# The entry of an expert layer: logits from x ahead of the normalised features, ranks by pairwise comparison, tokens gathered pair by pair

## The chip, the cores and the metric

The kernel runs on one core of a Trainium2 chip. The metric is the device time of one execution in microseconds; the time before is the median of three runs. TensorE is called PE here, VectorE DVE, ScalarE ACT, GpSimd POOL and SyncE SP, as in the profile.

## The reference

One step of a two-layer network on 128 context tokens and 128 latent tokens (D = 1024). Layer 0 is attention beside a short convolution and then a dense SwiGLU; layer 1 is a Conformer convolution and then a top-2-of-8 expert SwiGLU. The change touches only the entry of that last sub-layer:

```python
xp = xp + m_ctx[2] * op                                    # residual of the convolution
hp = _modulate(_rms(xp, norm_ffn[l]), m_ctx[3], m_ctx[4])  # x * rstd * gain * (1 + scale) + shift
logits = (t @ router).astype(jnp.float32)                  # t = hp and hs, 256 tokens, 8 experts
top_v, top_i = lax.top_k(logits, TOP_K)
w = jax.nn.softmax(top_v, axis=-1)
for e in range(N_EXPERTS):
    out = out + gates[:, e:e + 1].astype(t.dtype) * _swiglu(t, w_gu[e], w_down[e])
```

## The kernel before, in words

**Layout and stream.** Features lie along the partitions: `xT` and `hid` are [128, 8 blocks, 256 tokens]; the first 128 tokens are context, the last 128 latent. All weights come as pieces of 1 MB (128 x 2048 float32) from SP's queue into a ring of 7 slots (`raw`). ACT copies a piece, rounded, into a ring of 6 (`high`, lines 576, 834, 886), DVE subtracts it to the rest (`low`, lines 987, 1482, 1594), and PE makes three products of each pair of operands (lines 1729 to 1731, 1735 to 1737). A slot of either ring is free when PE has used its piece (`piece_used`, for `raw` also `direct_used`). An expert has 42 pieces in the order a0 b0 a1 b1 a2 b2 d0 a3 b3 d1 ...: a and b are the two halves of the gate/up weights of 256 columns, d the down weights. Nothing is scheduled at run time: each engine has its program written out by hand, runs it in order, and waits for counts of semaphores.

**The entry before (lines 484 to 861 for POOL and ACT, 1485 to 1705 for DVE, 2161 to 2271 for PE).** PE ends the last convolution product, `chunk(("pw2", 1, 1), ...)`. DVE adds it to `xT` two feature blocks at a time (`residual`, line 1132, four pairs p0 to p3), ACT squares each pair (`square_pair`, 587), DVE adds the squares up (1108, 1113), PE sums them over the partitions (`norm_sum`, 1789), DVE makes a mean of that (997), POOL the inverse root (483), PE spreads it over the partitions (`broadcast`, 1811, bank 7). Then for each pair DVE multiplies (`scaled`, 1008) and applies scale and shift to the context half (`modulate_context`, 1045), ACT to the latent half (`modulate_latents`, 597).

The logits come from the finished features: 8 matmuls against the router's columns with 256 moving columns each (2174), a copy by ACT (844), two transposes (2180). DVE finds the largest value, its first index, masks it and does that again (1511 to 1515, twice), and so has the mask M of the two chosen experts (1527). PE counts slots with five small matmuls (2202 to 2206), DVE makes positions (1532, 1533) and the one-hot matrices `pick` of the first two experts (`pick_pair`, 1583); ACT rounds them to `pickR` (860). Meanwhile PE has transposed the tokens, a tile of 128 tokens at a time (2185), into banks 0 to 3; ACT and DVE split them into `tokH` (847) and `tokL` (1520). The gather of a pair of experts is 32 matmuls (2244), high part in groups of two blocks and then low part; ACT copies each of the eight groups to `hidH`/`hidL` (867). The rows of x are transposed (`x_transposed`, 2194) and copied by ACT to `xrow` (946) for the output. `spare` (1819) are matmuls whose result nobody reads. `gate_up_first` waits for all eight copies, then the experts' products begin. After that ACT goes on with piece b1, the second `xrow` copy, an exponential, a2, the first silu, b2; DVE with b1, a2, `up`, b2, the small operations of `gate_values` (1539 to 1557), d0 and the next `up` (1599).

Of the kernel before, what the change touches and what calls it, by code (L numbers as in the profile page):

```python
# [162 lines left out]
def build(nc, t, outs):  # L163
    ctx = ExitStack()
    with ctx:
# [32 lines left out]
        pick = sb("pick", [P, TILES, 2 * P], where=ph)  # L198
# [45 lines left out]
        lgT = sb("lgT", [EXPERTS, TOK])  # L244
# [100 lines left out]
        def conv_tiles(u):  # L345

            return max(UC * u, DVE_TILES) - DVE_TILES, UC * (u + 1) - DVE_TILES

# [127 lines left out]
        def _(pool):  # L476
# [62 lines left out]
            pool.wait_ge(S("tok_T"), TILES)  # L539
            pool.wait_ge(S("logits"), 1)  # L540
# [21 lines left out]
        def _(a):  # L562
# [285 lines left out]

            def experts(first, split, passes):
                ge = passes * EXPERTS  # L850

                def picked(e):

                    a.wait_ge(S("pick_ready"), e + (ge + 1))
                    a.activation(pickR[:, :, 0:P], pick[:, :, 0:P], ACT.Copy).then_inc(S("pickR_ready"), 1)

                def pair_picked(q):

                    a.wait_ge(S("pick_ready"), 2 * q + 2)
                    a.activation(pickR[:, :, :], pick[:, :, :], ACT.Copy).then_inc(S("pickR_ready"), 2)  # L860
# [46 lines left out]
                def body(e, last):  # L907
                    for u in range(1, UNITS_E):
# [7 lines left out]
                        if u == 7 and not last and passes:  # L916
                            picked(e + 1)
                        if u == 7 and not last and not passes and e % 2:
                            pair_picked((e + 1) // 2)
# [24 lines left out]
                def row_out(tt):  # L944
                    a.wait_ge(S("x_T"), tt + 1)
                    st.mark(a.activation(xrow[:, tt, :], cat(bank[:, 4:6, :]), ACT.Copy), "x_row")

                if passes:
                    parts(0, 0, LEAD)
                    picked(0)  # L950
# [30 lines left out]
        def _(v):  # L981
# [515 lines left out]
            LG, M1, EQ, MASK1, LG2, MASK2, G, M, BACK, POS = range(10)  # L1497
# [6 lines left out]
            logits = bank[:, 7, 0:TILES * EXPERTS].rearrange("p (t e) -> p t e", t=TILES)  # L1504
            iota_back = r(BACK)[:, 0].unsqueeze(1).to_broadcast([P, TILES, EXPERTS])
            st.do(v.tensor_scalar(r(BACK)[:, 0], const[:, C_IOTA:C_IOTA + EXPERTS], -float(EXPERTS), None, ALU.add),
                  "route_part")

            def first_of_max(src, c_max, c_idx, out):

                st.do(v.tensor_reduce(small[:, c_max:c_max + TILES], src, AX, ALU.max), "route_part")
# [209 lines left out]
        def _(pe):  # L1721
# [490 lines left out]
            def experts(first, split, passes):  # L2212
# [85 lines left out]
                def body(e, last_expert):  # L2298
                    for u in range(1, UNITS_E):
# [8 lines left out]
                        if u == 3 and (last_expert or passes):  # L2308
                            for tt in range(TILES):
                                last = pe.transpose(bank[:, 6, tt * P:(tt + 1) * P], pick[:, tt, half(e):half(e) + P], ident)  # L2310
# [162 lines left out]
```

## Time and profile before

| | |
|---|---|
| median of three runs | 1479.55 us (1478.33 to 1483.22) |
| the profiled execution's own time | 1477.6 us |
| its span in the trace | 1475.8 us |
| granted PE clock, mean over the span | 0.996 |
| last convolution product starts | 483.52 us |
| first expert product starts | 507.54 us |

All times of the trace are us from the start of the span. In a timeline a row is a run of like instructions: start, time from its first start to its last end, engine, line, operation, output <- inputs, count, and in brackets the idle time ahead of it with what ended it. One call of a float32 matmul is two records on PE, a transpose or a float32r matmul is one. PE's busy time counts overlapping matmuls from issue to end, so on a stream of them the distance from start to start is what one costs.

### The profile page before, as it was taken

To read this page: it belongs to the slowest core of one execution; us is meant where nothing else is said; L and a number is where in the kernel's file an instruction comes from. 1 tells how busy PE (TensorE), PEld (TensorE's weight loads), DVE (VectorE), ACT (ScalarE), POOL (GpSimd) and SP (SyncE) were. 2 spreads that over 40 slices of the span, in tenths; PEclk is the share of its full clock that TensorE was granted. 3 is DMA by queue.
4 is the path that set the end of the run, shared out by engine and by line. 5 is a ranking of instruction groups with operands and counts; after the bars stand their busy time and mean duration, and the time that the engine had idled before them with its cause. 6 is when DMAs were issued, how large, how long until landed. Compare 5 with 4: busy or idle time off the path is not lost.

```text
span 1475.8 us, 20341 instructions
## 1 busy us (share of the span) xinstructions
PE 1437.4 (97%) x8408; PEld 1209.7 (82%) x8408; DVE 1143.3 (77%) x1077; ACT 935.1 (63%) x888; POOL 58.1 (4%) x61
## 2 busy tenths in 40 slices
PE   6999999999989999999999999999999999999997
PEld 5778899998968778888888888888888888888885
DVE  3565744445876699889879889878988987988997
ACT  2454643333414677777777777787777777777773
POOL 0210011000011100000000000000000000000010
PEclk9999999999999999999999999999999999999999
DMA  9867776756895499999989999989999998999993
GB/s 374 297 242 271 264 235 228 229 175 217 286 290 209 153 356 373 372 393 373 376 350 375 373 385 377 376 336 388 374 372 395 373 373 352 374 373 388 391 409 132
DMA packets 103571, 478.95 MB, mean 325 GB/s; under 512 B 8556, under 2 KB 39420, under 8 KB 54320
## 3 DMA queue, kind: packets, MB, share of 16 engines
q1 hardware_dynamic: 99696, 465.86, 83.4%
q0 software_dynamic: 3200, 10.98, 2.4%
q8 instruction: 69, 1.13, 0.3%
q10 hardware_dynamic: 576, 0.73, 0.2%
q14 instruction: 30, 0.25, 0.0%
HBM read 471.91 MB, written 5.63 MB: 324 GB/s over the span
## 4 chain that ended last, share of the span: by engine, by line
PE 86%; DVE 6%; DMA 4%; ACT 2%; issue 1%; POOL 0%; ACTq 0%; DVEq 0%; POOLq 0%
PE bank L1731 20%; PE bank L1729 20%; PE bank L1730 20%; PE bank L1735 5%; PE bank L1737 5%; PE bank L1736 5%; DVE low L1594 2%; PE bank L2279 2%; DMA raw<-w_in 1%; PE bank L1772 1%; PE bank L2067 1%; PE bank L2068 1%; PE bank L2069 1%; PE bank L2113 1%; PE bank L1789 1%
## 5 line engine op out<-in xcount | busy, mean ns | idle before, releaser
L1594 DVE TENSOR_TENSOR low<-raw,high 128x2048 fp32r<-128x2048 f32 x333 | 749.7, 2288 | 107.0 <-ACT high L886 105.6
L886 ACT ACTIVATE high<-raw 128x2048 fp32r<-128x2048 f32 x333 | 631.9, 1922 | 103.5 <-DMA raw<-moe 101.5
L1729 PE MATMUL bank<-high,hidH 128*128 128x512 f32 x896 | 349.5, 390 | 0.0
L1731 PE MATMUL bank<-high,hidL 128*128 128x512 f32 x896 | 349.1, 390 | 0.0
L1730 PE MATMUL bank<-low,hidH 128*128 128x512 f32 x896 | 348.6, 389 | 0.0
L1735 PE MATMUL bank<-hidH,high 128*128 128x256 f32 x736 | 211.5, 287 | 3.1 <-DVE hidL L1051 1.3
L1736 PE MATMUL bank<-hidL,high 128*128 128x256 f32 x736 | 208.1, 283 | 0.0
L1737 PE MATMUL bank<-hidH,low 128*128 128x256 f32 x736 | 208.1, 283 | 0.0
L1731 PEld LDWEIGHTS bank<-high,hidL 128*128 128x128 f32 x896 | 168.2, 188 | 35.0
L1729 PEld LDWEIGHTS bank<-high,hidH 128*128 128x128 f32 x896 | 168.2, 188 | 34.7
L1730 PEld LDWEIGHTS bank<-low,hidH 128*128 128x128 f32 x896 | 168.2, 188 | 34.6
L987 DVE TENSOR_TENSOR low<-raw,high 128x2048 fp32r<-128x2048 f32 (+2 forms) x59 | 134.5, 2289 | 75.0 <-ACT high L576 74.9
L1729 PE MATMUL bank<-high,upH 128*128 128x512 f32 (+1 forms) x462 | 188.7, 408 | 0.2 <-DVE upL L1189 0.2
L1731 PE MATMUL bank<-high,upL 128*128 128x512 f32 (+1 forms) x462 | 180.6, 391 | 0.0
L1730 PE MATMUL bank<-low,upH 128*128 128x512 f32 (+1 forms) x462 | 180.3, 390 | 0.0
L576 ACT ACTIVATE high<-raw 128x2048 fp32r<-128x2048 f32 (+2 forms) x59 | 110.6, 1888 | 91.0 <-DMA raw<-ffn_gu 44.9
L1735 PEld LDWEIGHTS bank<-hidH,high 128*128 128x128 f32 x736 | 140.9, 191 | 19.8 <-issue 15.3
L1736 PEld LDWEIGHTS bank<-hidL,high 128*128 128x128 f32 x736 | 141.0, 192 | 0.0
L1737 PEld LDWEIGHTS bank<-hidH,low 128*128 128x128 f32 x736 | 141.0, 192 | 0.0
L890 ACT ACTIVATE eact<-bank 128x256 f32<-128x256 f32 x112 | 42.8, 382 | 121.8 <-PE bank L1731 121.7
L1731 PEld LDWEIGHTS bank<-high,upL 128*128 128x128 f32 x462 | 86.7, 188 | 18.3
L1729 PEld LDWEIGHTS bank<-high,upH 128*128 128x128 f32 x462 | 86.8, 188 | 16.8 <-issue 1.2
(249 smaller groups left out, 1207.8 us busy)
## 6 DMA issues: line engine op xcount, KB each, us to landing
raw<-moe SPq DMA_DIRECT2D x336, 1024.0 KB, 5.2
raw<-ada_w SPq DMA_DIRECT2D x40, 1024.0 KB, 6.1
raw<-ffn_gu SPq DMA_DIRECT2D x44, 512.0 KB, 5.1
raw<-ffn_down SPq DMA_DIRECT2D x11, 1024.0 KB, 5.4
raw<-ada_first SPq DMA_DIRECT2D x8, 1024.0 KB, 14.9
raw<-w_in SPq DMA_DIRECT2D x8, 1024.0 KB, 8.7
raw<-conv_pw SPq DMA_DIRECT2D x16, 512.0 KB, 5.0
raw<-w_o SPq DMA_DIRECT2D x4, 1024.0 KB, 6.2
```

The source lines that it names most:

```text
L576: a.activation(high[:, n % SPLITS, 0:w], raw[:, m % RAWS, 0:w], ACT.Copy).then_inc(S("high_ready"), 1)
L886: a.activation(high[:, m % SPLITS, :], raw[:, n % RAWS, :], ACT.Copy).then_inc(S("high_ready"), 1)
L890: a.activation(eact[:, u % 2, :], bank[:, u % 2, 0:UNIT], ACT.Silu).then_inc(S("e_silu"), 1)
L987: v.tensor_tensor(low[:, STREAM[SPLIT[n]] % RAWS, 0:w], raw[:, STREAM[SPLIT[n]] % RAWS, 0:w], high[:, n % SPLITS, 0:w].bitcast(F32), ALU.s ...
L1594: v.tensor_tensor(low[:, n % RAWS, :], raw[:, n % RAWS, :], high[:, m % SPLITS, :].bitcast(F32), ALU.subtract).then_inc(S("low_ready"), 1)
L1729: pe.matmul(out, xh, wh, start=start, stop=False)
L1730: pe.matmul(out, xh, wl, start=False, stop=False)
L1731: return pe.matmul(out, xl, wh, start=False, stop=stop)
L1735: pe.matmul(out, wh, hidH[:, kk, :], start=start, stop=False)
L1736: pe.matmul(out, wh, hidL[:, kk, :], start=False, stop=False)
L1737: return pe.matmul(out, wl, hidH[:, kk, :], start=False, stop=stop)
L2279: last = pe.transpose(bank[:, 2 + u % 2, c * P:(c + 1) * P], eact[:, u % 2, c * P:(c + 1) * P], ident)
```

## The change

The logits are computed from `xT` itself. DVE multiplies the router's columns by gain and scale (`wr`, one copy for each tile), and adds up shift times router (`shift_w`), which one matmul spreads over the partitions (`shift_lg`). PE multiplies each pair of blocks of `xT` by `wr` as soon as its residual is done, in 16 calls with 8 moving columns; DVE then multiplies by the inverse root and adds the shift. Ranks come from all pairs of logits: an expert's count is the number of experts that beat it (`above`, `level`, `lower`), M is count < 2. The modulation of the features goes on between and behind these steps, by pairs; tokens are transposed, split and gathered by pairs of blocks too, and in the first gather high and low groups alternate. `gate_up(0, 0)` waits for its slots by pairs. The first expert's b0 is split between the second and third pair of the residual, a1 is rounded ahead of the modulation and its low part made behind the routing. `pick` is gone: DVE writes `pickR` itself. Most `spare` matmuls are gone. The top values for the softmax are made behind the gather (`top2_values`).

```diff
@@ POOL
-            pool.wait_ge(S("tok_T"), TILES)
-            pool.wait_ge(S("logits"), 1)
+            pool.wait_ge(S("tok_T"), 4)
             st.mark(pool.memset(xhat[:, :, :], 0.0), "y_part")
@@ ACT
             first_expert("a", 0)
-            for p in range(4):
-                square_pair(3, p)
-            first_expert("b", 0)
-            for k in range(KT):
-                modulate_latents(3, k)
-            first_expert("a", 1)
-            a.wait_ge(S("logits_T"), 1)
-            st.mark(a.activation(lgT[:, :], bank[0:EXPERTS, 6, 0:TOK], ACT.Copy), "logits_out")
-            for tt in range(TILES):
-                a.wait_ge(S("tok_T"), tt + 1)
-                st.mark(a.activation(tokH[:, tt, :], cat(bank[:, 2 * tt:2 * tt + 2, :]), ACT.Copy), "tok_high")
+            square_pair(3, 0)
+            square_pair(3, 1)
+            first_expert("b", 0)
+            square_pair(3, 2)
+            square_pair(3, 3)
...
+            first_expert("a", 1)
+            row_out(0)
+            for p in range(4):
+                modulate_latents(3, 2 * p)
+                modulate_latents(3, 2 * p + 1)
+                if p:
+                    token_high(p - 1)
+            token_high(3)
...
-                    pair_picked(0)
-                    row_out(0)
-                    pair_gather_out(0)
+                    first_gather_out()
                     parts(0, 3, 4)
@@ DVE
             first_expert("a", 0)
             gain_scale(3)
+            st.mark(v.tensor_tensor(wr[:, :, :, :], router_w.unsqueeze(2).to_broadcast([P, KT, TILES, EXPERTS]),
+                                    aff[:, :, :].unsqueeze(3).to_broadcast([P, KT, TILES, EXPERTS]), ALU.mult),
+                    "router_ready")
...
             v.wait_ge(S("x_biased"), 1)
-            residual(2)
+            residual(2, {2: lambda: first_expert("b", 0), 3: shift_read})
             norm_sums_read(3)
-            for p in range(4):
-                scaled(3, p)
-                for k in (2 * p, 2 * p + 1):
-                    modulate_context(3, k)
-            first_expert("b", 0)
...
+            v.wait_ge(S("logits"), 1)
+            v.wait_ge(S("rstd_ready"), 11)
+            for tt in range(TILES):
+                st.mark(v.scalar_tensor_tensor(r(LG)[:, tt], partial[:, tt], small[:, NORM_C + tt:NORM_C + tt + 1],
+                                               shift_lg[:, tt], ALU.mult, ALU.add), "route_part")
...
+            st.mark(v.tensor_tensor(level[:, :, :, :], other, own, ALU.is_ge), "route_part")
+            st.mark(v.tensor_tensor(above[:, :, :, :], other, own, ALU.is_gt), "route_part")
...
+            scaled(3, 0)
+            v.wait_ge(S("route_part"), st.n["route_part"])
+            st.mark(v.tensor_reduce(r(CNT), above[:, :, :, :], AX, ALU.add), "route_part")
+            modulate_context(3, 0)
+            v.wait_ge(S("route_part"), st.n["route_part"])
+            st.mark(v.tensor_scalar(r(M), r(CNT), 2.0, None, ALU.is_lt), "chosen")
+            modulate_context(3, 1)
+            v.wait_ge(S("chosen"), 1)
+            hidden_pair(1)
...
                     pick_pair(0)
                     st.do(v.tensor_reduce(small[:, 14:15], bank[:, 6, 16:16 + EXPERTS], AX, ALU.max), "slots_read")
+                    token_low(0)
+                    hidden_pair(2)
                     token_low(1)
+                    hidden_pair(3)
+                    token_low(2)
+                    token_low(3)
+                    top2_values()
                     first_expert("a", 1)
@@ PE, behind chunk(("pw2", 1, 1), ...)
+            st.mark(pe.matmul(bank[:, 4, 0:TILES * EXPERTS], ones, shift_w[:, :], start=True, stop=True), "shift_T")
...
+                pe.wait_ge(S("residual"), 8 + p + 1)
...
+            logits_pair(0)
+            logits_pair(1)
             norm_sum(3, 2)
-            spare(4, 0, 4)
+            logits_pair(2)
             norm_sum(3, 3)
-            spare(4, 0, 4)
-            broadcast(7, TOK, NORM_C, TILES, 11)
-            spare(4, 0, 6)
...
+            logits_pair(3)
...
+            pe.wait_ge(S("shift_read"), 1)
+            x_transposed(0)
+            broadcast(7, TOK, NORM_C, TILES, 11)
+            spare(3, 0, 6)
+            tokens_transposed(0)
             pe.wait_ge(S("chosen"), 1)
...
-            x_transposed(0)
-            spare(7, 2 * P, 3)
-            pe.wait_ge(S("slots_read"), 1)
+            for p in range(1, 4):
+                tokens_transposed(p)
...
+                def first_pair_gather():
+
+                    pe.wait_ge(S("pickR_ready"), 2)
+                    pe.wait_ge(S("slots_read"), 1)
+                    pe.wait_ge(S("t_ready"), 16)
+                    for part, g in first_gather:
+                        if part:
+                            pe.wait_ge(S("tok_low"), g + 1)
+                        else:
+                            pe.wait_ge(S("tok_high"), g + 1)
+                            if g >= 2:
+                                pe.wait_ge(S("slot_ready"), 2 * (g - 2) + 1)
+                        if (part, g) == (0, 3):
+                            x_transposed(1)
...
-                    pair_gather(0)
-                    x_transposed(1)
-                gate_up_first(0)
+                    first_pair_gather()
+                if passes:
+                    gate_up_first(0)
+                else:
+                    gate_up(0, 0, True)
```

`first_gather` is the order (high 0, low 0, high 1, low 1, high 2, low 2, high 3, low 3); `tokens_transposed(p)` waits for both halves of blocks 2p and 2p + 1 and does four transposes; `token_high(p)` and `token_low(p)` work on 128 x 512 elements; `hidden_pair(p)` is `scaled(3, p)` and two `modulate_context`. For the pairs of experts after the first, `pick_pair` writes `pickR` on DVE and ACT's copy of it is gone.

## Rows read from the trace of the kernel before

**Rows 1.** The page: busy time, share of the span and count of each engine.

```profile
PE 1437.4 (97%) x8408; PEld 1209.7 (82%) x8408; DVE 1143.3 (77%) x1077; ACT 935.1 (63%) x888; POOL 58.1 (4%) x61
```

**Rows 2.** Windows: stretch, length, busy time (count) of each engine, PEclk, DMA share, GB/s.

```profile
490.00:497.00 7.00, 6.07 (x33) 2.85 (x32) 6.36 (x14) 5.12 (x10) 1.12 (x2) 1.00 0.46 150
497.00:507.50 10.50, 9.76 (x84) 9.32 (x81) 7.79 (x22) 7.50 (x13) 2.32 (x2) 1.00 0.01 2
...
600.00:800.00 200.00, 200.00 (x920) 165.46 (x919) 173.59 (x121) 150.15 (x132) 1.10 (x2) 1.00 0.96 373
```

**Rows 3.** Timeline of PE, the one stall behind the entry.

```profile
525.77 0.44 PE L2279 MATMUL bank<-const,eact 128*128 128x128 f32 x2 [1.36 <-DVE eact L1599]
```

**Rows 4.** Timeline of ACT, last copies of the gather and what follows.

```profile
505.39 2.10 ACT L867 ACTIVATE hidL<-bank 128x512 fp32r<-128x512 f32 x4
507.31 1.97 ACT L886 ACTIVATE high<-raw 128x2048 fp32r<-128x2048 f32 x1
```

**Rows 5.** Timeline of DVE, from gain_scale to low b0.

```profile
476.12 0.17 DVE L1017 SCALAR_TENSOR_TENSOR aff<-mod,par 128x16 f32<-128x16 f32 x1
476.32 2.16 DVE L1132 SCALAR_TENSOR_TENSOR xT<-bank,mod,xT 128x128 f32<-128x128 f32 x8
480.96 1.13 DVE L1132 SCALAR_TENSOR_TENSOR xT<-bank,mod,xT 128x128 f32<-128x128 f32 x4 [2.48 <-PE bank L1737]
...
484.04 1.12 DVE L1132 SCALAR_TENSOR_TENSOR xT<-bank,mod,xT 128x128 f32<-128x128 f32 x4
487.08 0.16 DVE L997 TENSOR_SCALAR small<-bank 128x2 f32<-128x2 f32 x1 [1.91 <-PE bank L1789]
488.83 0.69 DVE L1008 TENSOR_TENSOR hid<-xT,bank 128x512 f32<-128x512 f32 x1 [1.59 <-PE bank L1811]
489.55 0.60 DVE L1045 TENSOR_SCALAR hid<-hid,aff,mod 128x128 f32<-128x128 f32 x2
...
493.77 2.28 DVE L1482 TENSOR_TENSOR low<-raw,high 128x2048 fp32r<-128x2048 f32 x1
```

**Rows 6.** Timeline of ACT, a square, b0 high, the first latent modulations.

```profile
485.20 0.63 ACT L587 ACTIVATE hid<-xT 128x512 f32<-128x512 f32 x1 [2.45 <-DVE xT L1132]
485.74 1.89 ACT L834 ACTIVATE high<-raw 128x2048 fp32r<-128x2048 f32 x1
489.55 0.88 ACT L597 ACTIVATE hid<-hid,mod,aff 128x128 f32<-128x128 f32 x2 [1.92 <-DVE hid L1008]
```

**Rows 7.** Timeline of PE: last norm_sum, broadcast, spare, first slot count, x transposes.

```profile
485.88 1.16 PE L1789 MATMUL bank<-const,hid 128*128 128x128 f32 x8 [0.15 <-ACT hid L587]
...
488.08 0.71 PE L1811 MATMUL bank<-const,small 128*128 128x128 f32 x4
488.63 1.50 PE L1819 MATMUL bank<-const 128*128 128x128 f32 x12
...
499.15 0.39 PE L2202 MATMUL bank<-rt,const 128*128 128x8 f32 x2
...
500.29 1.07 PE L2194 MATMUL bank<-const,xT 128*128 128x128 f32 x8
```

**Rows 8.** Timeline of DVE: positions, route, picks, slots_read.

```profile
500.47 0.17 DVE L1532 SCALAR_TENSOR_TENSOR rt<-bank,rt 128x16 f32<-128x16 f32 x1
...
500.97 0.87 DVE L1583 TENSOR_SCALAR pick<-const,route 128x128 f32<-128x128 f32 x4
501.76 0.16 DVE L1699 TENSOR_REDUCE small<-bank 128x1 f32<-128x8 f32 x1
```

**Rows 9.** Timeline of PE, the first pair's gather, high part.

```profile
502.71 2.15 PE L2244 MATMUL bank<-pickR,tokH 128*128 128x256 f32 x16 [0.68 <-ACT pickR L860]
```

**Rows 10.** Windows around two holes of PE in the convolution, as rows 2.

```profile
422.00:424.40 2.40, 0.02 (x3) 0.00 (x0) 2.40 (x7) 0.47 (x1) 0.00 (x0) 0.98 0.97 317
424.40:427.70 3.30, 3.18 (x32) 1.81 (x36) 3.30 (x10) 0.00 (x0) 0.00 (x0) 0.50 0.99 389
436.10:438.40 2.30, 0.02 (x4) 0.02 (x1) 2.30 (x7) 0.00 (x0) 0.00 (x0) 1.00 0.82 230
```

More of the change, by code:

```diff
@@ L197, in build @@
         eact = sb("eact", [P, 2, UNIT], where=ph)
-        pick = sb("pick", [P, TILES, 2 * P], where=ph)
+        wr = sb("wr", [P, KT, TILES, EXPERTS], where=ph)
+        above = sb("above", [P, TILES, EXPERTS, EXPERTS], where=ph)
+        level = sb("level", [P, TILES, EXPERTS, EXPERTS], where=ph)
+        lower = sb("lower", [P, EXPERTS, EXPERTS], where=ph)
+        shift_w = sb("shift_w", [P, TILES * EXPERTS], where=ph)
+        shift_lg = sb("shift_lg", [P, TILES, EXPERTS], where=ph)
         pickR = sb("pickR", [P, TILES, 2 * P], F32R, where=ph)
@@ L347, in conv_tiles, with first_gather_bank @@
             return max(UC * u, DVE_TILES) - DVE_TILES, UC * (u + 1) - DVE_TILES
+        first_gather = [(part, g) for g in range(4) for part in range(2)]
+        def first_gather_bank(part, g):
+            return g if part else 6 + g % 2
         def kept_rows(e):
@@ L1493, in _ @@
                     modulate_context(3, k)
-            first_expert("b", 0)
-            LG, M1, EQ, MASK1, LG2, MASK2, G, M, BACK, POS = range(10)
+            LG, CNT, MASK1, LG2, MASK2, G, M, POS = range(8)
             r = lambda i: rt[:, i]
@@ L2196, in x_transposed, with tokens_transposed @@
                 st.mark(last, "x_T")
-            spare(5, 0, 3)
+            def tokens_transposed(p):
+                for k in (2 * p, 2 * p + 1):
+                    pe.wait_ge(S("hid_ctx"), 3 * KT + k + 1)
+                    pe.wait_ge(S("hid_lat"), 3 * KT + k + 1)
+                for tt in range(TILES):
+                    for k in range(2):
+                        last = pe.transpose(bank[:, p, (2 * tt + k) * P:(2 * tt + k + 1) * P],
+                                            hid[:, 2 * p + k, tt * P:(tt + 1) * P], ident)
+                st.mark(last, "tok_T")
+            pe.wait_ge(S("shift_read"), 1)
[3 more added lines that the diff above has]
+            tokens_transposed(0)
             pe.wait_ge(S("chosen"), 1)
-            M = 7
+            M = 6
             before = const[:, C_BEFORE:C_BEFORE + P]
@@ L2228, in gather @@
                             last.then_inc(S("gathered"), 1)
+                def first_pair_gather():
[11 more added lines that the diff above has]
+                            x_transposed(1)
+                        for k in range(2):
+                            kk = 2 * g + k
+                            for tt in range(TILES):
+                                last = pe.matmul(bank[:, first_gather_bank(part, g), k * TOK:(k + 1) * TOK],
+                                                 (tokH, tokL)[part][:, tt, kk * P:(kk + 1) * P], pickR[:, tt, :],
+                                                 start=k == 0 and tt == 0, stop=k == 1 and tt == TILES - 1)
+                        last.then_inc(S("gathered"), 1)
                 def pair_gather(q):
@@ L2254, in ready, with gate_up @@
                     pe.wait_ge(S("low_ready"), e * PER_E + (m + 1))
-                def gate_up(e, u):
+                def gate_up(e, u, slots=False):
                     for kh, kind in enumerate("ab"):
@@ L2261, in gate_up @@
                             kk = kh * KH + k
+                            if slots and k % 2 == 0:
+                                pe.wait_ge(S("slot_ready"), kk + 2)
                             last = mm3(bank[:, u % 2, :], hidH[:, kk, half(e):half(e) + P], hidL[:, kk, half(e):half(e) + P],
@@ L2309, in body @@
                             for tt in range(TILES):
-                                last = pe.transpose(bank[:, 6, tt * P:(tt + 1) * P], pick[:, tt, half(e):half(e) + P], ident)
+                                last = pe.transpose(bank[:, 6, tt * P:(tt + 1) * P], pickR[:, tt, half(e):half(e) + P].bitcast(F32), ident)
                             last.then_inc(S("back_T"), 1)
```

121 lines of the change are left out of this document (62 added, 59 removed).

## The prediction

> **What bounds the kernel now.** I read the page first: PE is busy 97% of the span [rows 1]. Then the windows: in the middle of the experts PE is busy the whole time with the weight stream at 0.96 of the DMA engines, while between the last convolution product and the first expert product the DMA share falls to 0.46 and then to 0.01, because all seven slots are full [rows 2]. So the entry, 483.8 to 507.5, is a chain of short waits that nothing hides, and a microsecond more or less in it moves all that follows. Only one stall comes after it: at 525.77 PE waits 1.36 us for an `up` of DVE [rows 3]. That `up` stands behind an unbroken row of work: ACT leaves the gather copies at 507.31 [rows 4] and does b1, the `xrow` copy, two table loads and a2, b2; DVE then makes low b2, the gate values and low d0. The reader should see that the later time is set by when ACT leaves the gather copies, not by when PE starts a0: 18.5 us lie between 507.31 and 525.77, and all of them stay as they are.
>
> I rebuild the entry as the new programs order it, taking durations and hand-over gaps from rows, in times of the profiled span.
>
> **The residual (the step that decides).** Behind `gain_scale` DVE gets four more operations: two products of 128 elements, a sum of 128 to 16 and a comparison of 64. No row shows a product of that size with such strides. From 0.69 us for 512 elements and 2.28 for 2048 one element costs 1.04 ns and an operation 0.15, an estimate of 0.29 for 128; the bounds are the rows of 16 elements, 0.17, and of 512, 0.69 [rows 5], and the estimate stands near the low one because 128 does. With gaps the four take 1.2 us, and residual p0 starts at 477.5 where it started at 476.32 [rows 5]. Alone that would be free: DVE stood idle 2.48 us ahead of p2 [rows 5]. But b0 is put into that hole, and ACT makes its high part behind the squares of p0 and p1. A square starts 1.16 us behind the start of its pair and takes 0.63, and two pairs take 2.16 [rows 5, 6]; so the square of p1 starts at 479.7, b0 high runs 480.3 to 482.2 (1.89 us, [rows 6]), DVE waits for it, and low b0 (2.28, [rows 5]) ends at 484.4. Residual p2 starts there, **3.5 us later** than 480.96. Behind it the order is as before (3.08 us from p2 to p3, [rows 5]) with 0.2 more for `shift_read`: p3 at 487.6, its square at 488.8, `norm_sum` at 489.5 (485.88 before), the mean read 1.20 later at 490.7, the root for PE another 1.0 later [rows 5 to 7]: 3.6 us late in all. What it buys: low b0 is gone from 493.77 [rows 5].
>
> **The logits.** 16 calls with 8 moving columns and one for the shift. The nearest is the counting of slots, whose five calls fill 499.15 to 500.29, 0.22 us each [rows 7]: 3.7 us, of which 12 calls lie in PE's wait for the residual and cost nothing while that is late. The last four run 490.5 to 491.4, `x_transposed(0)` 0.9 more [rows 7], so the broadcast starts at 492.3 although the root is there at 491.7, and its result is there for DVE 0.75 later [rows 5, 7], at 493.0. DVE meanwhile makes the logits at 491.7 (2 operations), four pairwise ones of 0.29, and starts `scaled` at 493.3. Before it was 488.83 [rows 5]: 4.45 us late. Removed for it: 16 records of router product with 256 columns, the copy, two transposes and 13 of the small DVE operations, all behind the modulation's start at 489.55 and ahead of 499.15 [rows 5, 7].
>
> **Ranks, slots, picks.** `scaled` 0.6, the sum 0.29, a modulation 0.3, M 0.17, a modulation 0.3: M is there at 494.6 and blocks 0 and 1 are done at 494.95. PE transposes them (4 x 0.11), then counts slots; before, 1.32 us lay between the first count and DVE's position [rows 7, 8], now 495.4 to 496.8. DVE's `hidden_pair(1)` (1.24 a pair, [rows 5]) ends at 496.2 beneath that. Positions, picks and `slots_read` take 1.5 as before [rows 8]: 498.2. ACT's copy of `pick` (0.63) is gone from here.
>
> **Features and tokens in turn.** From 498.2 DVE and ACT hand each other work: token low 0 (0.68), `hidden_pair(2)`, wait for token high 1 which stands behind two latent modulations (0.88, [rows 6]) and lands at 501.0, low 1, `hidden_pair(3)`. ACT's last modulation ends at 503.2, PE transposes the last pair and starts the gather at 503.7, where it was 502.71; its eight groups cost 0.5 each as before [rows 9], with `x_transposed(1)` 0.9 within them: a0 starts at 508.6, **1.1 us late**. ACT, with token high 3 ahead of its eight copies of 0.52 [rows 4], leaves them at 509.35, **2.0 us late**. DVE's `top2_values` (1.2) and low a1 (2.3) end at 508.6, ahead of b1's high part at 511.3, so they cost nothing; they have 2.7 us to spare there, and beyond that low b1 is late by what they overrun. a1 was made at 503.09 before and is needed by PE only at 514. POOL's clearing of `xhat` and its one DMA go behind the fourth token transpose and nobody waits for them within hundreds of us. SP's queue isn't touched; its slot for piece 7 comes free with a0's end. The pairs of experts after the first lose a copy of 0.63 us on ACT, which isn't what PE waits for: nothing.
>
> The schedule gives **+2.0 us** at the stall at 525.77, with the nine operations of 128 elements on the chain at their bounds +0.9 to +5.6.
>
> **PE's clock.** Of 24 `spare` calls behind the convolution (two records each, [rows 7]) 6 are left. In the new schedule PE has nothing from 497.1 to 500.4, four transposes, nothing again to 503.3. Rows show both outcomes of such a hole: after 2.4 us with 0.02 busy the granted clock fell to 0.50 (1.2 of 2.4 GHz) and stayed there for 3.3 us of work; after another hole of 2.3 us it stayed at 1.00 [rows 10]. Here it is twice as much idleness, so I take it that the clock falls. It then covers the last transposes and the gather, which run at half speed for part of their 5 us: bounds 0 (it returned already) and 3.4 (twice the cost that the row shows, 3.3 x 0.5 = 1.65); I take the row's own, **+1.7**.
>
> The Trainium skill (TensorE: Matmul & The Clock Gate, Part 4: PE-mode transpose) says that transposes don't count as PE being busy the way matmuls do. By it the transposes in the hole wouldn't count at all, the clock would fall sooner and the last case below gains; the trace leans against it, as its clock stood at 1.00 in the stretch with the 8 x transposes, though matmuls lie on both sides of them [rows 2, 7].
>
> Sum: +3.7 us on the profiled execution's 1477.6. The median of the runs is 1479.55, 1.95 above it, so 1483.2.
>
> **The rivals.**
> The clock holds. For it: one hole of the two in rows 10 did no harm. Then +2.0, 1481.5.
> Slower: the clock falls early or returns late. Its place is PE from the residual on: a hole of 1.8 us ahead of `norm_sum` (485.6 to 487.4) and the holes after 497. If it is down from 489 as well, logits, x transposes and broadcast (3.4 us on the chain) take 1.7 more, and with 3.4 for the gather the sum is +5 to +7, 1485 to 1486.5. It decides once the clock costs over 2.4 us. For it: the `spare` matmuls that filled these holes are gone. Against it: the holes are broken by matmuls.
> Faster: the late b0 isn't late. If ACT's b0 were done when DVE arrives, 3.5 us go; with a clock that holds and the narrow matmuls hidden that is -1.5, and it takes small operations at their low bound and shorter hand-overs to get past -4.4. Against it: ACT runs in order, and b0's high part can't start before the square of p1, 3.4 us behind the start of residual p0 [rows 5, 6].
> The change doesn't do what it says: the logits leave the chain but broadcast and routing meet the same root, so that nothing is won or lost; then 1479.6.
>
> **How the numbers follow.** 0.3% is 4.4 us, about what a measurement of this kernel can tell from no change. Forecast (+2.7 to +4.5) 0.44; clock holds 0.15; slower rival 0.27; faster rival 0.11, most of it for hand-overs that I have wrong beyond my bounds; nothing won or lost 0.03. Of the forecast a tenth lies beyond the line at 1484.0, of the faster rival 0.02 short of the other: faster 0.09, same 0.59, slower 0.32. The range leaves out 0.2: 1476.8 (a small gain) to 1488.
>
> **What would show it.** Right: in the timeline of the changed kernel DVE waits some 2.5 us for ACT's high b0 and residual p2 starts near 484.4; `norm_sum`'s last part near 489.5; M near 494.6; gather from 503.7; ACT's b1 near 509.4 to 511; the stall ahead of the second `up` grows from 1.4 to about 2.4; PEclk of 0.5 for about 3 us between 500 and 509. Wrong: residual p2 before 483, the gather before 502, PEclk at 1.00 throughout, or PE stalls among the later experts, which I expect to be as dense as before.

## The result, and the profile after

The changed kernel took 1485.65 us (median of 13 runs, 1483.63 to 1489.69), the kernel before beside it on the same chip 1479.0 us (13 runs, 1476.63 to 1483.22). The ratio is 1.0044, with a 95% interval from 1.0036 to 1.0052: **slower by 6.65 us**. The profiled execution took 1485.8 us for a span of 1484.0 us.

The page of the changed kernel, busy time in us, share and instructions, and the granted clock in 40 slices:

```profile
PE 1439.0 (97%) x8388; PEld 1215.2 (82%) x8388; DVE 1146.4 (77%) x1084; ACT 932.6 (63%) x885; POOL 59.2 (4%) x61
PEclk9999999999999799999999999999999999999999
```

PE has less to do by 20 records and yet 1.6 us more of busy time than in [rows 1]. The one digit that isn't 9 is a slice of 37 us that begins at 482: there records take longer. Windows of the changed kernel show it (each line: length, busy time and records of PE, PEld, DVE, ACT and POOL, then the granted clock, the DMA share, GB/s):

```profile
487.00:488.60 1.60, 0.00 (x0) 0.00 (x0) 1.36 (x4) 0.29 (x1) 0.00 (x0) 1.00 0.98 415
489.40:499.50 10.10, 10.10 (x49) 10.10 (x50) 4.64 (x17) 4.79 (x7) 2.92 (x5) 0.50 0.20 48
501.50:502.90 1.40, 0.01 (x1) 0.00 (x0) 1.31 (x6) 0.00 (x0) 0.00 (x0) 1.00 0.00 0
503.20:513.20 10.00, 6.70 (x31) 6.36 (x32) 7.49 (x17) 5.92 (x12) 2.32 (x2) 0.50 0.00 0
600.00:800.00 200.00, 200.00 (x920) 165.37 (x919) 174.33 (x121) 150.29 (x130) 1.10 (x2) 1.00 0.97 373
```

PE is idle for 1.76 us (until 488.69), goes on, and at 489.3 the granted clock drops to 0.50, the 1.2 GHz level, for 10.2 us; it returns, and around the next hole it drops again for 10.2 us. Before, the entry had 1.00 in every window [rows 2]. Among the later experts nothing changed: 200.00 of 200 us in 600 to 800.

PE's timeline of the changed kernel, which answers to [rows 3, 7, 9] (start, duration, instruction, and in brackets the idle time ahead and who ended it):

```profile
485.00 1.93 PE L2223 MATMUL bank<-wr,xT 128*128 128x8 f32 x16
488.69 0.68 PE L1840 MATMUL bank<-const,hid 128*128 128x128 f32 x4 [1.76 <-DVE hid L1121]
489.21 1.63 PE L2223 MATMUL bank<-wr,xT 128*128 128x8 f32 x8
490.69 2.06 PE L1840 MATMUL bank<-const,hid 128*128 128x128 f32 x8
492.53 1.71 PE L2223 MATMUL bank<-wr,xT 128*128 128x8 f32 x8
494.10 1.95 PE L2240 MATMUL bank<-const,xT 128*128 128x128 f32 x8
496.69 2.77 PE L1870 MATMUL bank<-const 128*128 128x128 f32 x12
504.87 1.09 PE L2251 MATMUL bank<-const,hid 128*128 128x128 f32 x4 [3.37 <-ACT hid L606]
507.59 1.09 PE L2251 MATMUL bank<-const,hid 128*128 128x128 f32 x4 [1.62 <-ACT hid L606]
508.33 1.20 PE L2307 MATMUL bank<-pickR,tokH 128*128 128x256 f32 x4
509.33 1.05 PE L2307 MATMUL bank<-pickR,tokL 128*128 128x256 f32 x4
515.25 0.40 PE L1780 MATMUL bank<-high,hidH 128*128 128x512 f32 x1
534.36 0.44 PE L2363 MATMUL bank<-const,eact 128*128 128x128 f32 x2 [2.33 <-DVE eact L1644]
```

Eight records of the logits take 1.63 us where sixteen took 1.93, and the eight transposes of x take 1.95. Four gather records start the group at 508.33 and the next group follows 1.00 us later, where a group took 0.5 before. The stall at the second `up` is there, grown from 1.36 us [rows 3] to 2.33. The new operations of DVE, its waits and the start of `scaled`, which answer to [rows 5], and the last gather copy and b1 of ACT, to [rows 4]:

```profile
477.54 0.29 DVE L1495 TENSOR_TENSOR wr<-par,aff 128x128 f32<-128x128 f32 x1
477.75 0.40 DVE L1498 TENSOR_TENSOR above<-mod,par 128x128 f32<-128x128 f32 x1
...
478.63 2.16 DVE L1140 SCALAR_TENSOR_TENSOR xT<-bank,mod,xT 128x128 f32<-128x128 f32 x8
483.29 2.29 DVE L1490 TENSOR_TENSOR low<-raw,high 128x2048 fp32r<-128x2048 f32 x1 [2.50 <-ACT high L843]
485.50 1.12 DVE L1140 SCALAR_TENSOR_TENSOR xT<-bank,mod,xT 128x128 f32<-128x128 f32 x4
494.68 0.29 DVE L1542 TENSOR_TENSOR level<-rt 128x128 f32<-128x128 f32 x1
496.94 0.69 DVE L1016 TENSOR_TENSOR hid<-xT,bank 128x512 f32<-128x512 f32 x1 [1.11 <-PE bank L1862]
...
515.47 0.59 ACT L878 ACTIVATE hidL<-bank 128x512 fp32r<-128x512 f32 x1
515.95 1.92 ACT L905 ACTIVATE high<-raw 128x2048 fp32r<-128x2048 f32 x1
```

**One scale for all runs.** The convolution ahead of the entry ends at different times in different executions: its last product started at 482.0 to 485.2 us, 483.52 before and 484.74 in the changed kernel. So I count from that product, T. The profiled pair differs by 8.2 us in its spans, of which 1.22 lies ahead of T; a profile of one execution can't say whether that belongs to the change, and since it varies from kernel to kernel with the same code I give it no cause. The stretch behind the stalled `up` varies too: to PE's last record it is 940.2 us in the changed kernel and 942.3 in e1, with the same work there; the experiments show where 1.6 us of that lie. Positions are what the experiments are read by, medians are the check.

All columns are us from T. Res p2 is the start of DVE's third pair of the residual, scaled its first `scaled`, gather PE's first gather matmul, a0 its first expert product, b1 high ACT's first operation behind the gather copies; `up` is PE's second group of matmuls that waits for DVE's `up`, with the stall ahead of it, and next `up` is the third group. The last column says how long the clock stood at 0.50 between T and the stalled `up`:

| kernel | res p2 | scaled | gather | a0 | b1 high | stalled `up` | next `up` | clock at 0.50 |
|---|---|---|---|---|---|---|---|---|
| before | -2.56 | 5.31 | 19.19 | 24.02 | 23.79 | 42.25 [1.36] | 51.0 | never |
| changed | 0.76 | 12.20 | 23.59 | 30.51 | 31.21 | 49.62 [2.33] | 58.3 | 10.2 + 10.2 |
| e1 holes filled | 0.76 | 9.60 | 19.94 | 24.69 | 25.39 | 43.80 [2.37] | 54.1 | never |
| e2 b0 early | -1.83 | 9.02 | 20.07 | 26.83 | 27.53 | 45.92 [2.35] | 54.6 | 6.8 + 10.2 |
| e3 before, no spares | -2.55 | 5.34 | 19.82 | 27.12 | 26.96 | 45.35 [1.35] | 54.1 | 6.8 + 6.8 |
| e4 first hole filled | 0.75 | 9.58 | 20.28 | 26.08 | 26.78 | 45.17 [2.35] | 55.5 | 6.8 |
| e5 e1 + pairs first | 0.76 | 9.59 | 17.87 | 22.63 | 23.33 | 41.71 [2.35] | 52.1 | never |
| e6 b0 early, filled | -1.85 | 7.73 | 18.08 | 22.84 | 23.54 | 41.94 [2.33] | 52.2 | never |
| e7 all three | -1.83 | 10.38 | 18.67 | 23.43 | 24.13 | 42.52 [2.36] | 51.2 | 6.8 |
| e8 before, direct picks | -2.56 | 5.32 | 18.46 | 23.31 | 23.08 | 41.54 [1.37] | 50.3 | never |
| e9 e7, denser | -1.82 | 8.41 | 16.70 | 21.46 | 22.16 | 40.55 [2.32] | 49.3 | never |
| e10 e8 + b0 early | -2.56 | 5.31 | 17.69 | 22.55 | 22.32 | 40.77 [1.35] | 49.5 | never |
| e11 before, gates later | -2.56 | 5.31 | 19.18 | 24.01 | 23.78 | 40.71 [none] | 49.2 | never |
| e12 e9 + gates later | -1.82 | 8.41 | 16.69 | 21.44 | 22.14 | 38.03 [none] | 46.4 | never |

### The profile page after: what moved, and what is told of

The parts are those of the page before. It is cut to its first block, busy times and chain, and to the rows that moved or that the text cites. A ratio compares the mean times of both kernels' runs of the same rounds, so it can differ in the third digit from the quotient of the medians.

```text
span 1484.0 us, 20305 instructions
## 1 busy us (share of the span) xinstructions
PE 1439.0 (97%) x8388; PEld 1215.2 (82%) x8388; DVE 1146.4 (77%) x1084; ACT 932.6 (63%) x885; POOL 59.2 (4%) x61
## 4 chain that ended last, share of the span: by engine, by line
PE 89%; DVE 4%; DMA 3%; ACT 2%; issue 1%; POOL 0%; ACTq 0%; SPq 0%; DVEq 0%; POOLq 0%
PE bank L1782 20%; PE bank L1780 20%; PE bank L1781 20%; PE bank L1786 5%; PE bank L1787 5%; PE bank L1788 5%; PE bank L2363 2%; PE bank L1823 1%; PE bank L2118 1%; PE bank L2119 1%; PE bank L2120 1%; PE bank L2164 1%; PE bank L1840 1%; PE bank L2326 1%; DMA shifted<-conv_rows 1%
```

## Experiments

The theory after the result: the schedule costs what was forecast, some 2 us, and the clock the rest, more than forecast. The rival: the clock is a bystander, and the longer entry comes from its chain of waits, b0 above all. The means are `spare` matmuls: products of an identity whose result nobody reads, which the kernel before has and the changed one dropped.

**e1, PE's holes filled with spare matmuls.**

```diff
             logits_pair(1)
+            spare(5, 0, 6)
             norm_sum(3, 2)
             logits_pair(2)
+            spare(5, 0, 2)
             norm_sum(3, 3)
...
             for p in range(1, 4):
                 tokens_transposed(p)
+                if p < 3:
+                    spare(3, 0, (12, 8)[p - 1])
```

> The changed kernel with spare matmuls in PE's four holes: 6 calls ahead of the first norm_sum, 2 ahead of the second, 12 and 8 between the transposes of the token pairs; nothing else. Clock theory (the two falls of the granted clock cost about 5.4 us of the loss): the granted clock stays at 1.00 through the entry, the gather starts near 503.7 + the offset of the convolution, the kernel gets 4 to 5.5 us faster than the changed one and lands 1 to 3 us above the kernel before (ratio 1.0005 to 1.002). Rival (the order of the work is what costs, the clock only shows it): at most 2 us better than the changed kernel, ratio to before at or above 1.003.

It gave 1480.51 against 1478.5 us, 1.0018 [1.0009, 1.0027], where the changed kernel had 1.0044. Its windows:

```profile
484.00:490.00 6.00, 5.68 (x49) 5.41 (x48) 3.90 (x12) 2.42 (x3) 0.00 (x0) 1.00 0.50 175
490.00:498.00 8.00, 7.22 (x67) 7.06 (x66) 5.99 (x23) 3.90 (x7) 2.92 (x5) 1.00 0.36 131
498.00:507.60 9.60, 8.61 (x75) 8.29 (x74) 7.55 (x17) 6.44 (x14) 2.33 (x2) 1.00 0.01 3
```

The clock stands at 1.00 through the entry. The residual is as late as in the changed kernel, 0.76, and the stalled `up` comes at 43.80 instead of 49.62. So the two falls cost **5.8 us** up to there. By the ratios it is 0.0026 of 1479, 3.8 us, and by the medians 5.1. What is left over before is the schedule: 1.55 us by the position of the `up`, 2.7 by the ratio. More PE work made the kernel faster; nothing else was changed.

The profile of e1 shows where positions and ratios part. Behind the stall of 2.37 us the clock falls once more, for 3.4 us:

```profile
524.50:526.70 2.20, 0.00 (x0) 0.00 (x0) 2.20 (x3) 1.57 (x2) 0.00 (x0) 1.00 1.00 398
526.80:527.70 0.90, 0.90 (x4) 0.66 (x5) 0.90 (x2) 0.43 (x2) 0.00 (x0) 0.99 0.94 400
528.10:531.10 3.00, 3.00 (x8) 2.32 (x8) 3.00 (x2) 3.00 (x2) 0.00 (x0) 0.50 0.16 68
```

In the changed kernel the same stall, 2.33 us, is followed by a clock of 1.00:

```profile
534.40:540.00 5.60, 5.60 (x25) 4.50 (x26) 5.60 (x4) 5.17 (x4) 0.00 (x0) 1.00 0.57 186
```

So e1 gives 1.6 us back, and at the next `up` it is 4.2 us ahead of the changed kernel and 3.1 behind the kernel before, near the 3.8 and 2.7 of the ratios. The profiles of e4, e5 and e6 have this fall too; those of e2, e7 and e9, with the same stall, don't.

That the clock's loss isn't peculiar to the profiled execution is seen in the mean granted clock, which is on record for every run: 0.988 to 0.992 in the 13 of the changed kernel, 0.993 to 0.997 in the 12 of e1, 0.995 to 0.998 in the 32 of the kernel before beside e1. Two falls of 10.2 us lower the mean by 0.007.

**e2, b0 early**: ACT makes b0's high part right behind a0's, ahead of the squares.

```diff
             first_expert("a", 0)
+            first_expert("b", 0)
             square_pair(3, 0)
             square_pair(3, 1)
-            first_expert("b", 0)
```

> The changed kernel with ACT's high part of b0 ahead of the first square instead of behind the second. Theory (b0's late high part delays residual p2 by 3.5 us, of which 2.5 is DVE waiting for it): DVE no longer waits, residual p2 starts about 2.5 us earlier, and norm_sum too; PE's first hole shrinks by as much, so the first fall of the clock may go as well (1.7 to 2.5 us more). 2.5 us faster than the changed kernel if the falls stay, 4 to 5 if the first goes. Rival (PE's clock alone sets the entry, b0 hides in it): within 1 us of the changed kernel.

1480.07 us, 1.0008 [0.9998, 1.0017]. Residual p2 starts 2.6 us sooner, and the `up` 3.7 us sooner than in the changed kernel, though the clock still falls twice:

```profile
482.00:484.00 2.00, 2.00 (x21) 2.00 (x19) 1.81 (x6) 0.00 (x0) 0.00 (x0) 1.00 0.44 127
484.00:486.00 2.00, 2.00 (x19) 2.00 (x20) 0.60 (x3) 1.37 (x2) 0.00 (x0) 1.00 0.94 385
486.20:488.00 1.80, 1.80 (x12) 1.80 (x11) 0.16 (x1) 0.86 (x1) 0.88 (x2) 0.50 0.16 64
496.40:506.40 10.00, 6.14 (x28) 5.80 (x29) 7.49 (x17) 5.62 (x11) 2.32 (x2) 0.50 0.00 0
```

The first fall is shorter, 6.8 us, so part of the 3.7 is the clock's; e6 below has the gain of b0 by itself. By the ratios e2 is 5.3 us faster than the changed kernel, more than its position shows, and no run shows where the rest lies. These lines also hold a surprise: PE shows no idle time in the four microseconds ahead of the first fall. So the hole of 1.76 us, which is gone here, isn't needed for a first fall.

**e3, the kernel before without its spare matmuls** (24 calls behind the convolution taken out, nothing else).

```diff
             norm_sum(3, 2)
-            spare(4, 0, 4)
             norm_sum(3, 3)
-            spare(4, 0, 4)
             broadcast(7, TOK, NORM_C, TILES, 11)
-            spare(4, 0, 6)
...
```

> The kernel before with its 24 spare calls behind the convolution taken out, nothing else. Clock theory: these calls are what kept the clock at 1.00 in the old entry; without them it falls at least once between 484 and 503, and the kernel gets 1.5 to 4 us slower (ratio 1.001 to 1.003). Rival (the old entry's holes are short enough by themselves): no fall in the granted clock, within 1 us of before.

Windows of e3:

```profile
487.70:494.30 6.60, 5.20 (x14) 1.62 (x14) 6.32 (x13) 4.67 (x9) 1.51 (x3) 0.50 0.45 153
501.30:507.90 6.60, 5.59 (x26) 5.62 (x27) 3.64 (x4) 4.62 (x8) 0.00 (x0) 0.50 0.00 0
```

Two falls in the old schedule too. They leave `scaled` where it was (5.34), cost 0.6 us by the gather and 3.1 by a0 and the stalled `up` (45.35 against 42.25): the price is paid in the gather, the densest stretch of PE work on the chain. The median moved by 1.0 us only, 1.001 [0.9999, 1.0021]. So the loss by position is shown in the profiled execution, and the time doesn't confirm its size; the forecast of 1.5 to 4 us slower was missed on the low side.

**e4, only the first hole filled** (the two fills ahead of the parts of `norm_sum` from e1, without those between the token transposes).

```diff
             logits_pair(1)
+            spare(5, 0, 6)
             norm_sum(3, 2)
             logits_pair(2)
+            spare(5, 0, 2)
             norm_sum(3, 3)
```

> The changed kernel with spare matmuls only ahead of the two norm_sums (6 and 2 calls). Clock theory: the first fall (10.2 us at half clock around norm_sum, logits, x transposes, broadcast) goes, the second (around the gather) stays; 1.5 to 3 us faster than the changed kernel, M near 494.6 + offset, the gather still at half speed. Rival (the first fall is hidden beneath the root and DVE's small operations): under 1 us faster.

1481.48 us, 1.0025 [1.0015, 1.0035]. Eight calls give back 4.45 of the 5.8 us by position (2.8 of 3.8 by the ratios). `scaled` is at 9.58 as in e1, the gather at 20.28. Of the two falls only the second is left, and it is shorter (498.0 to 504.8) and ends in the gather:

```profile
490.00:497.00 7.00, 4.88 (x43) 4.47 (x41) 5.64 (x22) 3.26 (x6) 2.43 (x5) 1.00 0.44 125
498.00:504.60 6.60, 3.95 (x18) 3.61 (x19) 4.29 (x11) 3.94 (x9) 1.71 (x1) 0.50 0.00 0
```

It costs 1.4 us (45.17 against 43.80). That is the fall that the forecast priced at 1.7; the one that it left out is the dearer. At the next `up`, where both e1 and e4 have paid for the fall behind the stall, e4 is 2.8 us ahead of the changed kernel, as by the ratios.

**e5, e1 with the hidden pairs first**: DVE finishes `hidden_pair(2)` and `(3)` before it makes any `token_low`; the fills are 10 and 2.

```diff
-                    token_low(0)
                     hidden_pair(2)
-                    token_low(1)
                     hidden_pair(3)
+                    token_low(0)
+                    token_low(1)
                     token_low(2)
```

> The changed kernel with holes filled (as in e1, but 10 and 2 calls between the token transposes) and DVE's hidden pairs 2 and 3 ahead of all four low token parts. Theory (once the clock holds, the turn-taking of DVE and ACT over features and tokens is the largest piece left: e1 started a0 24.7 us behind the last convolution product): the last modulation ends some 2.2 us sooner, the gather starts near 17.7 instead of 19.9, ACT leaves its copies 1.5 to 2.5 us sooner, and the kernel is 1.5 to 2.5 us faster than e1, near the kernel before (ratio 0.999 to 1.001). Rival (the gather is paced by ACT's copies, which still stand behind the token high parts): a0 moves by under 0.7 us.

1479.74 us, 1.0005 [0.9994, 1.0017]. The gather starts 2.07 us sooner than in e1, a0 and b1 2.06: turn-taking of DVE and ACT is a cost of its own in the change, and nothing gives it back later. The ratio moves by 0.0013, 1.9 us.

**e6, b0 early with the holes filled**, e2's edit with 3 spare calls ahead of `norm_sum(3, 2)` and (12, 8) between the tokens.

> The changed kernel with b0's high part ahead of the squares and holes filled (3 calls ahead of the first norm_sum, none ahead of the second, 12 and 8 between the token transposes). Theory (late b0 costs 2.6 us of its own, beside the clock): a0 starts 1.5 to 2.6 us sooner than in e1 (22.1 to 23.2 behind the last convolution product), ratio to before 0.9995 to 1.001; if three calls don't hold the clock through the narrow matmuls, a fall of about 7 us appears 4 us behind the convolution as in e2 and 1 to 2 us of the gain are lost. Rival (b0's lateness was covered once the clock holds): a0 as in e1.

1479.83 us, 1.0006 [0.9995, 1.0017]. With the clock at 1.00 the early b0 is worth 1.85 us at a0 (22.84 against 24.69), of the 2.6 that the residual gains.

**e7, all three** (e6, the hidden pairs first, (10, 2) fills).

> The changed kernel with b0 early, hidden pairs first and the holes filled. If the three costs are separate and add up: a0 near 20.5 to 21 behind the last convolution product against 24.0 in the kernel before, ACT leaves the gather copies 2 to 3 us sooner than before, 2 to 3 us faster than the kernel before (ratio 0.998 to 0.9987). Rival (one of them hides another): no better than the better of e5 and e6.

1477.55 us, 0.9983 [0.997, 0.9995], but the positions missed: `scaled` at 10.38, where e6 had 7.73 with the same calls ahead of it. Windows of e7:

```profile
484.00:487.00 3.00, 3.00 (x30) 3.00 (x29) 2.42 (x7) 0.41 (x1) 0.00 (x0) 1.00 0.64 208
488.00:494.60 6.60, 6.60 (x33) 6.60 (x33) 1.85 (x8) 2.04 (x2) 2.84 (x5) 0.50 0.07 25
```

and of e6:

```profile
484.00:487.00 3.00, 3.00 (x29) 3.00 (x28) 2.55 (x8) 0.34 (x2) 0.00 (x0) 1.00 0.58 199
488.00:494.60 6.60, 5.83 (x54) 5.66 (x53) 4.08 (x15) 3.70 (x6) 2.91 (x5) 1.00 0.18 71
```

The stretch ahead is alike in both, PE busy throughout, and the clock falls in one and not in the other. The forecast of 20.5 to 21 for a0 was missed (23.43).

**e8, the kernel before with DVE writing the picks directly** in the gather's type, so that ACT's copy of them goes (one part of the change alone).

```diff
-                            ins = v.tensor_scalar(pick[:, tt, w * P:(w + 1) * P], const[:, C_IOTA:C_IOTA + P],
+                            ins = v.tensor_scalar(pickR[:, tt, w * P:(w + 1) * P], const[:, C_IOTA:C_IOTA + P],
...
-                    a.activation(pickR[:, :, :], pick[:, :, :], ACT.Copy).then_inc(S("pickR_ready"), 2)
```

> The kernel before with one part of the change alone: DVE writes pickR itself, ACT's copies are gone, and PE waits for the high token parts instead. Theory (ACT's 0.63 us copy lay on the chain between picks and gather, for the first pair alone): gather starts 0.5 to 0.7 us sooner, ratio 0.9993 to 1.0; nothing from the later pairs. Rival: ACT's x row copy and gather copies are the chain there, so that the end of the copies moves by under 0.2 us; or the float32r write costs DVE more than 0.28 us each.

1477.23 us, 0.9987 [0.9977, 0.9998]. Gather, a0, b1 and `up` all come 0.7 us sooner: a good part of the change, by itself.

**e9, e7 with `spare(5, 0, 6)`** where it had 3 calls.

> e7 with 6 instead of 3 spare calls ahead of the first norm_sum; nothing else. In e7's profiled execution the clock was low for 6.8 us from 4 us behind the convolution on, although PE had work without a break there, most of it the narrow matmuls with 8 columns; in e6, with the same calls, it held. Theory (the narrow matmuls hardly hold the clock, and dense ones among them do): no fall in the entry, norm_sum's last part 0.8 us later than in e7 by the added calls, a0 near 21.5 behind the convolution, median 0.5 to 1.5 us below e7's (ratio 0.997 to 0.9983). Rival (the fall does not hang on these calls): the fall is there again, and the median is 0 to 0.8 us above e7's.

1477.06 us, 0.9987 [0.9978, 0.9996]. The profiled execution has no fall in the entry, and the `up` comes at 40.55, 2.0 sooner than in e7. With the clock held the costs add up: e1's a0 at 24.69, less 2.06 (e5), less 1.85 (e6), and 0.68 more for the three added calls (`scaled` 8.41 against 7.73) is 21.46, where e9's a0 stands.

The forecast that the median falls below e7's was missed: the two don't differ (0.9983 and 0.9987). The mean clocks of e7's runs lean towards a fall that only some of them have: six runs with 0.997 or 0.998 took 1473.8 to 1477.8 us, six with 0.993 to 0.996 took 1477.3 to 1480.0. A fall of 6.8 us lowers the mean by 0.0023; but falls in the convolution ahead of the entry (3.4 or 6.8 us between 424 and 443 in eleven of the fourteen profiles) are in the mean as well. So whether the three calls held the clock stays open.

**e10, e8 with b0 made early on ACT and DVE**, the counterpart of e9 in the old schedule.

```diff
             first_expert("a", 0)
+            first_expert("b", 0)
...
-            first_expert("b", 0)
+            first_expert("a", 1)
...
-            residual(2)
+            residual(2, {2: lambda: first_expert("b", 0)})
```

> The kernel before with two parts of the change: DVE writes pickR itself (as e8), and b0 is split early: ACT's high part ahead of the squares, DVE's low part in its idle time ahead of residual p2, a1's high part where b0's was, and 2 instead of 4 spare calls behind the router product. Logits still come from the finished features. Theory (with a1 out of the way the copy of the logits starts 0.8 us sooner, and DVE's low b0 is free in the idle time, since it ends before PE's product for p2): residual p2 within 0.2 us of before, first routing operation 0.7 to 0.9 us sooner, a0 1.3 to 1.6 us sooner than before (22.4 to 22.7 behind the convolution), ratio 0.9978 to 0.999. Rival (low b0 pushes residual p2 out): p2 over 0.5 us late, no better than e8 (0.9987).

1476.72 us, 0.999 [0.9981, 0.9999], the `up` at 40.77. The old logits with two parts of the new schedule reach the same place as the new logits with everything mended (e9, 40.55), to 0.2 us. The new order does start a0 1.1 us sooner (21.46 against 22.55), but ACT leaves the gather copies at nearly the same time (22.16 and 22.32), and that decides.

**e11 and e12, the gate values later**: `gate_values()` of DVE goes from behind low b2 into the first expert's body, in the kernel before (e11) and in e9 (e12). DVE's chain to the stalled `up` loses its small operations.

```diff
                         act_low(e, u - 1)
+                        if u == 8 and not passes and e == 0:
+                            gate_values()
...
                     parts(0, LEAD - 1, LEAD)
-                    gate_values()
```

> The kernel before with DVE's gate values (18 small operations, 3.8 us) moved from ahead of the first expert's low d0 into its ninth unit; nothing else. Theory (the stall ahead of the second up is set by ACT's leaving of the gather copies plus the row b2, gate values, d0 on DVE): the stall of 1.36 us goes, 1.2 to 1.4 us faster than before (ratio 0.9991), and a0's start is unchanged. Rival (PE then waits for low d0 or for the moved operations later): the stall moves, under 0.4 us gained.

> e9 (b0 early, hidden pairs first, holes filled) with the gate values moved as in e11. Theory: e9's stall of 2.3 us goes as well, since only the same row of work stands ahead of it, so that PE's work behind the entry starts 4 us sooner than in the kernel before (1.7 of e9 and 2.3): ratio 0.9968 to 0.9976. Rival: another wait stands there, 0 to 1 us gained over e9.

e11: 1478.05 us, 0.9991 [0.9982, 1.0]. e12: **1473.22 us** (1472.46 to 1475.27, 5 runs), 0.9961 [0.9948, 0.9975], below both kernels. The stall at the second `up` is gone in both (PE in e12):

```profile
522.14 0.38 PE L2367 MATMUL bank<-const,eact 128*128 128x128 f32 x2
```

By the next `up` e11 is 1.8 us ahead of the kernel before and e12 2.8 ahead of e9. Not all of it stays. A single wait, of 1.1 us in e11 (between 900 and 1000) and 1.0 in e12 (behind 1400), stands in the stall's place much later. In e11's profile the rest is lost as well: PE has no idle time in 1200 to 1400 and yet 917 records there where the kernel before has 920, and at the last `up` e11 is 1.4 us behind the kernel before. No run shows a cause for that, so e11 shows that the stall goes and not that the kernel gains by it; its interval ends at 1.0. In e12 1.9 us are left at the last `up` but one and 0.7 at the last, where the medians show 3.8 (1477.06 and 1473.22, the kernel before beside them 1479.12 and 1478.78); e12's profiled execution was its slowest run. That e12 is below the kernel before is measured; what of its gain over e9 is due to the gate values is not shown beyond these figures.

## Why the prediction was right and where it was wrong

I forecast +3.7 us, 1483.2, and called no measurable change likeliest. It was +6.65, 1485.65, inside the range and past the line of 4.4 us: the slower rival (+5 to +7), to which I had given 0.27, happened.

- **The first step holds.** The entry decides and the later time follows ACT's leaving of the gather copies: from b1 to the stalled `up` lie 18.4 us in the changed kernel (31.21 to 49.62), 18.5 before (23.79 to 42.25), 18.4 in e1. The later experts and their DMA share didn't change. In e11 and e12 the stall goes when the gate values leave that row, so they do stand in it. What the step left out is that the grown stall can bring a fall of its own, as in e1.
- **The residual.** Four DVE operations 1.09 us (forecast 1.2), those of 128 elements at 0.29 to 0.40 each (0.29); DVE's wait for b0 2.50 (2.5); p2 at 0.76 from T (forecast 484.4, which is 0.9). e2 shows the cause: with b0 early p2 comes 2.6 us sooner.
- **Logits, ranks, tokens.** With the clock held (e1): `scaled` 9.60 (forecast 9.8), gather 19.94 (20.2), a0 24.69 (25.1), b1 25.39 (25.8), stall 2.37 (2.4), schedule +1.55 at the stalled `up`, +2.7 by the ratio (forecast +2.0). The steps and the sum of the schedule stand.
- **The step that failed is PE's clock: a term mis-sized, +1.7 us with bounds of 0 and 3.4, where it measured 5.8 by position** (3.8 by the ratios). I took one fall, about the gather, and 3.3 us of work at half rate. There were two, of 10.2 us each. The first, from 489.3, came behind the hole of 1.8 us ahead of `norm_sum` that I had named in the rival and counted as harmless because matmuls break it. By the position of `scaled` it had cost 2.6 us (12.20 against 9.60); by the start of the gather, with token transposes under the second fall, the clock had cost 3.65; the gather at half speed added 2.2. The rival's own prices were 1.7 and 3.4, so its sum was near and its parts were not: that it came out is in part luck. Its threshold, 2.4 us of clock, was passed. That the hole itself brought the first fall is not shown: e1 and e4 hold the clock with 8 calls around it, but e2 has no such hole and the clock falls there all the same.
- The choice between them went wrong in the reading of [rows 10]. I took the cost of one fall in a short stretch as the price here. But what counts is how much PE work on the chain lies under a fall, and in the entry nearly all of it does: `norm_sum`, logits, x transposes, broadcast, gather. e3 shows it in the old schedule: its first fall, beneath waits for DVE, leaves `scaled` where it was, and its second, in the gather, costs 2.5 us.

The Trainium skill (TensorE: Matmul & The Clock Gate, section "A second HAM failure mode: psum-queue depth-cycling") describes, for a kernel with 512-column bf16 matmuls that cycles through its PSUM queues, an engine that idles briefly and often between groups of matmuls, so that its clock swings between the two levels, and the cost is paid again between bursts. The pattern of this trace agrees: two falls in 24 us and 5.8 us paid; no run here shows that PSUM has a part in it. By the Trainium skill's rule on transposes, which the prediction cites, the x transposes would be where to look for the first fall; the trace shows the clock down from 489.3, 4.8 us ahead of the first of them, and in e1 it holds through them.

What the change was worth without its side effects: direct picks gave 0.7 us; the early logits, pairwise ranks and tokens by pairs, which no run separates, together gave nothing that the experiments can find (e9 against e10: 0.2 us); b0, put into a hole for which its input came too late, cost 1.85 us until it was made early enough, and the turn-taking over features and tokens 2.06.

## What to carry to other kernels

Before taking filler matmuls out, or moving work so that PE meets new holes, price the clock by the PE work on the chain that a fall would cover, not by the hole; then try it with the holes filled, as that run splits schedule from clock. Look for falls behind the place where you read positions, too: the one behind e1's stall hid 1.6 us. An operation put into another engine's idle time must have its input by then: look for what the producer does first. And when the bound is one stalled product behind a long row of small work, take out of that row what nobody needs yet.

## What the hardware showed unexpectedly

- The clock fell twice with no hole ahead of it. In e2 (from 486.1) and e7 (from 487.9) it stood at 0.50 for 6.8 us though PE's records show no idle time in the 4 and 3 us ahead, when it ran the logits' narrow matmuls, `norm_sum` and, in e7, three spare calls; in e6, with the same calls as e7 and the same busy 3.00 of 3.00, it stayed at 1.00. Busy time as the records show it didn't tell whether the clock would hold, and the experiments don't settle what does.
- The same hole had different outcomes. Behind a stall of 2.3 us ahead of the second `up` the clock fell for 3.4 us in e1, e4, e5 and e6 and stayed at 1.00 in the changed kernel, e2, e7 and e9. The fall around the gather lasted 10.2 us in the changed kernel and 6.8 in e4.
- Narrow matmuls cost nearly as much as wide ones: 16 records with 8 columns took 1.93 us at 1.00, 0.12 each, and 0.20 each at 0.50, where 8 records with 128 columns took 1.07 [rows 7], 0.13 each.
